# Split-float32 feed-forward tiles: the high weights against both halves of the activations in one 512-column product, halves added by VectorE

**Profile.** The page is one execution under the profiler, slowest core; times in us unless marked ns, Lnnn a source line. Parts: engine busy times, 40 slices in busy tenths (PEclk is TensorE's granted clock), DMA queues, the critical chain, the costliest instruction groups (busy, mean ns, idle before and its releaser), DMA issues.

```text
span 1341.8 us, 24407 instructions
## 1 busy us (share of the span) xinstructions
PE 1313.3 (98%) x9739; PEld 1223.8 (91%) x9752; DVE 927.7 (69%) x1458; ACT 687.4 (51%) x1075; POOL 96.7 (7%) x93
## 2 busy tenths in 40 slices
PE   8999999999999999999999999999999999999998
PEld 8999999998899999887999999899998888999997
DVE  6655557767675555687676666799897975766665
ACT  5444346556554444675554444577642644544442
POOL 1000000000000000130000000013201720000000
PEclk9999999999999999999999999999998999999999
DMA  8555544630365555323365555345431123655551
GB/s 330 200 187 184 181 168 173 220 126 1 110 220 188 188 188 188 127 95 119 133 220 188 188 188 184 122 166 169 169 106 63 64 89 132 218 190 188 188 188 64
DMA packets 30603, 214.87 MB, mean 160 GB/s; under 512 B 3648, under 2 KB 3776, under 8 KB 5184
## 3 DMA queue, kind: packets, MB, share of 16 engines
q1 hardware_dynamic: 30096, 212.23, 45.3%
q0 software_dynamic: 432, 1.57, 0.3%
HBM read 212.74 MB, written 1.05 MB: 159 GB/s over the span
## 4 chain that ended last, share of the span: by engine, by line
PE 86%; DVE 9%; ACT 2%; issue 2%; DMA 0%; POOL 0%; SPq 0%; POOLq 0%; ACTq 0%; DVEq 0%
PE bank L497 76%; DVE w_lo L2101 2%; PE bank L808 2%; PE bank L858 1%; PE bank L827 1%; ACT w_hi L1394 1%; DVE arena L2698 1%; DVE par L2696 1%; DVE aT_lo L2336 1%; PE bank L1048 0%; PE bank L1275 0%; DVE xn L2785 0%; PE bank L753 0%; PE bank L543 0%; DVE z_silu L2762 0%
## 5 line engine op out<-in xcount | busy, mean ns | idle before, releaser
L2101 DVE TENSOR_TENSOR w_lo<-raw,w_hi 128x2048 fp32r<-128x2048 f32 x194 | 447.4, 2307 | 185.8 <-ACT w_hi L1394 185.5
L497 PE MATMUL bank<-aT_hi,w_hi 128*128 128x256 f32 x1664 | 472.2, 284 | 0.0
L497 PE MATMUL bank<-aT_hi,w_lo 128*128 128x256 f32 x1664 | 470.8, 283 | 0.0
L497 PE MATMUL bank<-aT_lo,w_hi 128*128 128x256 f32 x1664 | 470.8, 283 | 0.0
L1394 ACT ACTIVATE w_hi<-raw 128x2048 fp32r<-128x2048 f32 x198 | 378.0, 1910 | 96.4 <-PE bank L497 93.3
L497 PEld LDWEIGHTS bank<-aT_lo,w_hi 128*128 128x128 f32 x1664 | 319.2, 192 | 1.5
L497 PEld LDWEIGHTS bank<-aT_hi,w_hi 128*128 128x128 f32 x1664 | 319.2, 192 | 1.5
L497 PEld LDWEIGHTS bank<-aT_hi,w_lo 128*128 128x128 f32 x1664 | 319.2, 192 | 0.0
L497 PE MATMUL bank<-w_hi,aT_hi 128*128 128x256 f32 (+1 forms) x560 | 172.6, 308 | 5.4 <-DVE w_lo L2101 3.0
L497 PE MATMUL bank<-w_hi,aT_lo 128*128 128x256 f32 (+1 forms) x560 | 168.5, 301 | 0.0
L497 PE MATMUL bank<-w_lo,aT_hi 128*128 128x256 f32 (+1 forms) x560 | 168.5, 301 | 0.0
(11 more groups left out here) (365 smaller groups left out, 1338.3 us busy)
## 6 DMA issues: line engine op xcount, KB each, us to landing
raw<-weights SPq DMA_DIRECT2D x198, 1024.0 KB, 4.9
post_gain<-post_gains POOLq DMA_DIRECT2D x3, 512.0 KB, 4.3
residual<-x SPq DMA_DIRECT2D x2, 512.0 KB, 3.9
raw<-weights SPq DMA_DIRECT2D x2, 512.0 KB, 6.3
out<-residual SPq DMA_DIRECT2D x2, 512.0 KB, 2.6
par<-params SPq DMA_DIRECT2D x1, 809.0 KB, 11.3
con<-consts SPq DMA_DIRECT2D x1, 520.0 KB, 10.2
con<-consts SPq DMA_DIRECT2D x1, 64.0 KB, 4.1
```

The lines of the kernel that those rows point to most:

```text
L497: last = nc.tensor.matmul(to, lhsT, rhs, start=start and n == 0, stop=stop and n == 2)
L2101: nc.vector.tensor_tensor(w_lo[:, i % 3, :], raw[:, i % 3, :], w_hi[:, i % 3, :].bitcast(f32), ALU.subtract).then_inc(w_lo_done, 1)
```

**Starting point.**

| | before |
|---|---|
| time, median of 3 | 1347.08 us |
| profiled execution | 1343.69 us, span 1341.8 us |
| TensorE clock granted | 0.997 |
| PE busy | 1313.3 us (98%) |
| PE weight load | 1223.8 us (91%) |
| DVE busy | 927.7 us (69%) |
| ACT busy | 687.4 us (51%) |
| DMA | mean 160 GB/s |

**Reference program.**

```python
def swiglu(h, w_gate, w_up, w_down):
    return (jax.nn.silu(h @ w_gate) * (h @ w_up)) @ w_down

# first_block, D_FF = 2816
h = swiglu(rms_norm(x, ff1_norm_pre[l]), ff1_w_gate[l], ff1_w_up[l], ff1_w_down[l])
x = x + 0.5 * rms_norm(h, ff1_norm_post[l])
h = hybrid_mixer(rms_norm(x, mix_norm_pre[l]), ...)
x = x + rms_norm(h, mix_norm_post[l])
h = swiglu(rms_norm(x, ff2_norm_pre[l]), ff2_w_gate[l], ff2_w_up[l], ff2_w_down[l])
x = x + 0.5 * rms_norm(h, ff2_norm_post[l])
```

**Modification.** In the tiles of `ff1` and `ff2`, the high and low activations of a slice lie side by side, and one product of `w_hi` with all 512 columns takes the place of two with 256. The product of `w_lo` with the 256 high columns is added to the left half. Gate and up now fill a bank each, so two tiles instead of four have banks. VectorE adds the two halves of each bank, one `tensor_reduce` for gate and one for up, and writes the sums to SBUF; tanh and the silu steps read them there. TensorE's wait for a bank is on the up sum of two tiles before. The flipped first tile of `ff2` is copied by VectorE instead. The angle arithmetic of the rotation tables moves from behind tile 3 of `ff2` to behind tile 1 on VectorE, ScalarE's sines to behind its tile 2; the rest stays behind tile 3. `glu1` and `glu2` keep the three products.

```diff
--- before.py
+++ after.py
@@ -92,8 +92,8 @@
 
         with nc.sbuf_tensor("late", [128, 4, 512], f32) as late:
             pass
-        aT_hi = sb("aT_hi", [128, 8, SEQ], f32r)
-        aT_lo = sb("aT_lo", [128, 8, SEQ], f32r)
+        aT = sb("aT", [128, 8, 2, SEQ], f32r)
+        aT_hi, aT_lo = aT[:, :, 0, :], aT[:, :, 1, :]
 
         with nc.sbuf_tensor("z_silu", [128, 8, 512], f32) as z_silu:
             pass
@@ -283,6 +283,7 @@
 
         rows_ready, turned, turned_hi, turned_lo = sem("rows_ready"), sem("turned"), sem("turned_hi"), sem("turned_lo")
 
+        gate_sum, up_sum = sem("gate_sum"), sem("up_sum")
         gate_scaled, gate_conv, gate_tanh = sem("gate_scaled"), sem("gate_conv"), sem("gate_tanh")
         hid_ready, hid_hi, hid_lo = sem("hid_ready"), sem("hid_hi"), sem("hid_lo")
         y_done = sem("y_done")
@@ -497,6 +498,12 @@
                     last = nc.tensor.matmul(to, lhsT, rhs, start=start and n == 0, stop=stop and n == 2)
                 return last
 
+            def both_parts(to, w, k):
+
+                nc.tensor.matmul(to[:, :], w[0], aT[:, k, :, :].rearrange("p a c -> p (a c)"),
+                                 start=k == 0, stop=False)
+                return nc.tensor.matmul(to[:, 0:256], w[1], aT_hi[:, k, :], start=False, stop=k == 7)
+
             def weights(i, a, b):
                 return w_hi[:, i % 3, a:b], w_lo[:, i % 3, a:b]
 
@@ -631,7 +638,10 @@
                         pe.wait_ge(first_half, list(FFNS).index(name) + 1)
                     else:
                         pe.wait_ge(w_lo_done, i + 1 + 6 * q)
-                    if f0 + f >= 4:
+                    if not conv and f >= 2:
+
+                        pe.wait_ge(up_sum, f0 + f - 1 + 4 * q)
+                    elif f0 + f >= 4:
                         pe.wait_ge(hid_ready, f0 + f - 3 + 4 * q)
                     to = bank[4 + f % 4]
                     for part in range(2):
@@ -644,6 +654,9 @@
                                 pe.wait_ge(turned_lo, turn(name) + k // 2 + 1)
                             if f == 1 and part == 1 and k == 0 and name in HALVED:
                                 flip_back(name)
+                            if not conv:
+                                last = both_parts(bank[4 + 2 * (f % 2) + part], weights(i, at, at + 128), k)
+                                continue
                             last = exact(to[:, 256 * part:256 * part + 256], weights(i, at, at + 128), left(k),
                                          k == 0, k == 7)
                     last.then_inc(item_done, 1)
@@ -1410,8 +1423,9 @@
                     step = 1 if name in NORMS else 2
                     for k in range(0, 2, step):
                         last = nc.scalar.activation(
-                            hi[:, 2 * j + k:2 * j + k + step, :].rearrange("p a c -> p (a c)"),
-                            source[:, 256 * k:256 * (k + step)], ACT.Copy, scale=scale(2 * j + k))
+                            hi[:, 2 * j + k:2 * j + k + step, :],
+                            source[:, 256 * k:256 * (k + step)].rearrange("p (a c) -> p a c", c=SEQ),
+                            ACT.Copy, scale=scale(2 * j + k))
                     last.then_inc(turned_hi, 1)
 
             def norm_squares(name):
@@ -1445,8 +1459,11 @@
 
                 def tile(f, i, q):
                     gate = bank[4 + f % 4][:, 0:256]
-                    act.wait_ge(item_done, i + 1 + 6 * q)
-                    tanh_of = gate
+                    if conv:
+                        act.wait_ge(item_done, i + 1 + 6 * q)
+                    else:
+                        act.wait_ge(gate_sum, (f0 and 22) + f + 1 + 4 * q)
+                        tanh_of = f_gate[:, f % 2, :]
                     if conv:
                         tap = P("ffn_conv")[:, 72 * (name == "glu2"):72 * (name == "glu2") + 72]
                         bias = P("ffn_bias")[:, 24 * (name == "glu2"):24 * (name == "glu2") + 24]
@@ -1468,7 +1485,7 @@
                         split(i + 3)
                     if name == "ff1" and f == 3:
                         set_up()
-                    if name == "ff2" and f == 3:
+                    if name == "ff2" and f == 2:
                         set_up_tables()
 
                 def down(m, i, q):
@@ -2126,9 +2143,8 @@
                     for k in range(0, 2, step):
                         tiles = slice(2 * j + k, 2 * j + k + step)
                         last = nc.vector.scalar_tensor_tensor(
-                            lo[:, tiles, :].rearrange("p a c -> p (a c)"), source[:, 256 * k:256 * (k + step)],
-                            scale(2 * j + k), hi[:, tiles, :].rearrange("p a c -> p (a c)").bitcast(f32),
-                            ALU.mult, ALU.subtract)
+                            lo[:, tiles, :], source[:, 256 * k:256 * (k + step)].rearrange("p (a c) -> p a c", c=SEQ),
+                            scale(2 * j + k), hi[:, tiles, :].bitcast(f32), ALU.mult, ALU.subtract)
                     last.then_inc(turned_lo, 1)
 
             def pre_norm(name):
@@ -2375,11 +2391,26 @@
                         nc.vector.scalar_tensor_tensor(g[:, 2:256], gate[:, 0:254], at_tile(tap, f, q, 0),
                                                        g[:, 2:256], ALU.mult, ALU.add).then_inc(gate_conv, 1)
                         gate = g
+                    else:
+
+                        dve.wait_ge(item_done, i + 1 + 6 * q)
+                        if f == 0 and name in HALVED:
+                            nc.vector.tensor_copy(g, gate).then_inc(gate_sum, 1)
+                            nc.vector.tensor_copy(f_hid[:, 0, :], up).then_inc(up_sum, 1)
+                        else:
+                            sums = [bank[4 + 2 * (f % 2) + part] for part in range(2)]
+                            halves_of = [b[:, :].rearrange("p (a c) -> p c a", a=2) for b in sums]
+                            nc.vector.tensor_reduce(g, halves_of[0], AX.X, ALU.add).then_inc(gate_sum, 1)
+                            nc.vector.tensor_reduce(f_hid[:, f % 2, :], halves_of[1], AX.X, ALU.add)\
+                                .then_inc(up_sum, 1)
+                        gate, up = g, f_hid[:, f % 2, :]
                     dve.wait_ge(gate_tanh, f0 + f + 1 + 4 * q)
 
                     nc.vector.scalar_tensor_tensor(f_tanh[:, f % 2, :], f_tanh[:, f % 2, :], 1.0, gate,
                                                    ALU.add, ALU.mult).then_inc(silu_step, 1)
                     dve.wait_ge(silu_step, f0 + f + 1 + 4 * q)
+                    if not conv:
+                        dve.wait_ge(up_sum, (f0 and 22) + f + 1 + 4 * q)
                     nc.vector.scalar_tensor_tensor(f_hid[:, f % 2, :], f_tanh[:, f % 2, :], 0.5, up,
                                                    ALU.mult, ALU.mult).then_inc(hid_ready, 1)
                     late_split = f == n_tiles - 1
@@ -2392,6 +2423,8 @@
                         split(i + 3)
                     if name == "ff1" and f == 3:
                         set_up()
+                    if name == "ff2" and f == 1:
+                        angles()
                     if name == "ff2" and f == 3:
                         set_up_tables()
 
@@ -2916,7 +2949,7 @@
 
                 nc.vector.tensor_scalar(lam[:, 5:6], lam[:, 4:5], -1.0, -0.2, ALU.mult, ALU.add)
 
-            def set_up_tables():
+            def angles():
 
                 link(nc.vector.tensor_copy(pos, pos_i[:, :]))
                 for t in range(2):
@@ -2930,6 +2963,9 @@
                 for part in (6.28125, 0.0019350051879882812, 3.019916e-07):
                     link(nc.vector.scalar_tensor_tensor(rest, trig[:, 3, :], -part, rest, ALU.mult, ALU.add))
                 nc.vector.tensor_scalar(rest, rest, 3.1415925, -3.1415925, ALU.min, ALU.max).then_inc(trig_args, 1)
+
+            def set_up_tables():
+
                 dve.wait_ge(trig_done, 1)
                 nc.vector.tensor_copy(cos_sin[:, 2:4, :].rearrange("p a b -> p (a b)"), trig[:, 1, :])
```

**Predicted.** The prediction took TensorE to set the time of both networks. From 1347.1 us it took 9.2 for wide products and added 1.8 at the ends and 1.3 at the starts: 1341.0 us, 80% range 1338.0 to 1344.5.

**Outcome.** Change in run time: -0.26%.

The changed kernel takes 1343.06 us (median of 21 runs, 1340.96 to 1345.44) against 1347.08 us (median of 21, 1343.81 to 1349.28). The ratio is 0.9974 with a 95% interval of 0.9968 to 0.9981: faster by 2.6 to 4.3 us.

What follows compares the result with a forecast made beforehand.

Steps and rivals of the forecast that it cites:

- The step that missed: Hidden tiles of both networks: one wide product for two narrow saves 0.0133 us, 16 times per tile, 9.2 us over 43 tiles.
- VectorE's sums are hidden in mid-network: Mid-network: two 0.69 us sums per tile, 59 us in all, stay hidden; down products absorb the 5.6 against 5.55 us lag.
- The feared side: Hidden tiles: sums reading far-apart elements take over 2.2 us each, VectorE sets the pace; about 1357 us at 2.6; slower 0.06.
- Its two prices: Tile pairs: above 2.2 us per sum VectorE exceeds 16.5 us; at 2.6 us it loses 0.8 us in each of 20 pairs.
- The price at each network's end: Last hidden tile: sums, steps and split take 3.3 us, half a down product covers 2.7; with lag, 0.9 us lost, twice.
- The price at the starts: Start of each network: VectorE still splits weights and has set-up work among the tiles; 0.5 to 1 us each, 1.3 summed.
- change little: Second network's first tiles: spreading out the angle arithmetic was to change little; no size given.
- A reading of the profile: Whole profiled span: TensorE was said to be busy over 98% of it.

**Why the forecast of 1341 us came close, and which step missed.**

The measured change is 1347.08 to 1343.06 us, 4.0 us, where 6.1 us were forecast; the time lies within the range of 1338.0 to 1344.5 us. Only some 2.5 us of the 4.0 us are work that the change saves.

**The main cause of the gain** is that one product of 512 columns takes the place of two of 256 in 43 tiles of a kernel in which TensorE is busy 98% of the time. Two tiles fell from 11.51 to 11.29 us. With the wide product taken back in seven of eight slices and everything else kept, the kernel took 1347.24 us, ratio 1.0003 (0.9992 to 1.0014) to before, so nothing else in the change gains.

**The step that missed is the size of that term.** The forecast added the paces of two runs of equal products, 0.227 us for 512 columns and 0.120 us for 256, and took 0.0133 us off per slice, 9.2 us in all. In turns of one wide (512 columns) and one narrow (256) product, as the changed kernel runs them, the two take 0.353 us, not 0.347 us. A tile gains 0.11 us, not 0.21 us: about 4.7 us over 43 tiles, and the 19 down products (the products with the down weights) that follow two tiles at the slow pace give 0.03 us each, some 0.5 us, back. It was the order that cost this: with eight wide and then eight narrow products, and nothing else altered, two tiles took 11.15 us and the kernel 1339.31 us, ratio 0.9946. So in the better order a tile gains 0.18 us, 7.7 us over 43 tiles; the last 0.03 us of the forecast's 0.21 us did not come in any order tried. Two wide and two narrow in turn took 11.14 us for two tiles; in turns of one on shifted slices 11.27 us; in turns of one without VectorE's sums 11.29 us. What in TensorE makes turns of one slow is open. It is not fixed by the order alone: in the first tiles of the second network the change itself ran them at 0.347 us a slice (four slices in 1.39 us from 383.61 to 385.00).

**That VectorE's sums are hidden in mid-network held.** The two sums of a tile, which add the halves of its banks, cost 0.69 us each as forecast, 59.0 us in all. A tile's chain on VectorE is 5.53 us (5.6 us was forecast), TensorE's tile 5.65 us, and TensorE waits for no bank. The feared side, sums over far elements at several times the price, did not occur. Its two prices did not fit together: if four sums of 2.2 us just filled the 16.5 us of two tiles, four of 2.6 us would lose 1.6 us, not the 0.8 us forecast.

**The price at each network's end held roughly:** 0.9 us was forecast twice, for TensorE waiting for the last hidden tile, which now needs the sums first. The last down products went from 10.23 and 10.24 to 10.95 and 10.94 us, 0.7 us each; without the sums they were back at 10.27 and 10.26 us.

**The price at the starts was put too high,** 1.3 us in sum. The first network pays nothing: its first four tiles took 23.27 us with the sums and 23.28 us without. The second pays 0.45 us, waiting for weights that VectorE split late. That took both the sums and the angle arithmetic moved behind its second tile: the wait was gone with the angles back behind the fourth tile, and also with the sums left out. The forecast that spreading the angles would "change little" held, with a small minus: the second network took 185.21 us with them moved back, 185.43 us as changed.

A reading of the profile was slightly off too: TensorE was busy 1313.3 of 1341.8 us, just under 98% of the span and not over it. Nothing in the sum hangs on that.

Put together: 4.7 - 0.5 - 1.4 - 0.45 is about 2.3 us. The two networks of the profiles show 2.1 us, and an estimated 0.4 us comes in the four tiles ahead. The rest of the measured 4.0 us is not work saved. At equal granted clock the change is worth 2.3 to 2.7 us; 0.9 us more comes from its runs having met the higher clock more often (0.997 in 10 of 21 runs, against 5 of 25 of the kernel before), and 0.5 us from comparing medians, as the means differ by 3.5 us. The forecast had no term for either, so a part of its closeness is luck: 2.5 us were gained where 6.1 us were forecast.

**What to carry to other kernels.**

Where TensorE sets the time, one product on two operands laid side by side saves the fixed part of a product, here 13 ns each time; read the pace of the very order that will run, for turns of one wide and one narrow product took half of that saving (0.11 us of 0.21 us a tile were left), and two and two gave most of it back (0.18 us). Price work for the engine that feeds TensorE as a chain from a product's end to the next weights: 5.53 us of VectorE against 5.65 us of TensorE was free in the middle and cost 0.7 us at each network's end, where no further tile hides it. When a difference is a few tenths of a per cent, sort the runs by granted clock and compare the same phases of two traces before trusting a median or a single span.

**What the runs showed of the hardware.**

- Products of 256 float32r columns with a new weight load each start 0.120 us apart, those of 512 columns 0.227 us: 13 ns over the columns at 2.4 GHz in both. The Trainium skill ("TensorE: Matmul & The Clock Gate", "Back-to-back issue gap") has about 2.5 ns over the columns for an isolated gap; in this stream, with a weight load for each product, 13 ns were measured, and the measurement decides.
- One wide and one narrow product in turns of one take 0.353 us, in turns of two or eight 0.347 us, with the same instructions in both. In one stretch, the first tiles of the second network, turns of one ran at 0.347 us, in two kernels (the change, and the one without sums), and at the slow pace in a third (the angles moved back: 14.21 us in place of 13.97 us for two and a half tiles).
- The slow pace carries on for a few products. The down product, 24 products of 512 columns, takes 5.50 us when turns of one run right up to it and 5.45 us behind turns of two, and all of the difference lies in its first seven distances (1.64 us against 1.59 us). Behind turns of one on shifted slices, which end in two narrow products, it takes 5.45 us too. Behind the 256-column products of the kernel before it takes 5.47 us.
- After 1022 to 1026 us, in which TensorE was busy 1.9 and 1.6 us of 4 in two executions of the kernel before, its clock was granted at the lower level (0.50 in a window of 4 us). It stayed there longer in the second, and the part behind the second network was 2.0 us longer. Over 25 runs of this kernel the mean time goes from 1344.3 us at a granted clock of 0.997 to 1348.7 us at 0.994. Why the changed kernel met 0.997 more often, and whether that is more than chance, is open.
